# Wide products in three feed-forwards: high and low activations side by side in one product of 512 moving columns

## The chip, the cores and the metric

The kernel runs on one core of one Trainium2 chip. The metric is the time of one execution in microseconds (us) on the device, as the median of several runs. Five engines work side by side, each through its own list of instructions in order: TensorE (PE, with its weight loads as PEld), VectorE (DVE), ScalarE (ACT), GpSimd (POOL) and SyncE (SP), which here only issues the DMAs. They meet through semaphores.

## The reference

Two transformer blocks run one after the other on 256 tokens of width 1024. The first has a mixer (attention and a gated recurrence), a feed-forward with a convolution, and a gated embedding. The second has a SwiGLU feed-forward, a mixer with two attentions, and a second SwiGLU feed-forward. Vectors from a condition (`ada_w`) scale and shift the norms of the second block. What matters here are the three feed-forwards, all of inner width 2816:

```python
def conv_glu(h, w_gate, w_up, conv_w, conv_b, w_down):      # first feed-forward
    a = h @ w_gate
    u = h @ w_up
    ap = jnp.pad(a, ((0, 0), (pad, pad), (0, 0)))
    c = conv_b
    for j in range(CONV_WIDTH):                             # 3 taps along the tokens
        c = c + ap[:, j:j + S] * conv_w[j]
    return (jax.nn.gelu(c, approximate=False) * u) @ w_down

def swiglu(h, w1, w3, w2):                                  # second and third
    return (jax.nn.silu(h @ w1) * (h @ w3)) @ w2
```

All of it is in float32.

## The kernel before

**Three products for one.** A float32 product is made of three products in a reduced format (fp32r). Each weight chunk `raw` (128 partitions x 2048, 1 MB, from HBM) is rounded by ScalarE to `whi` (L498), and VectorE subtracts to get the rest, `wlo` (L962). The activations are split in the same way, into `hh` and `hl` for the input of a feed-forward, `oh` and `ol` for its hidden values. TensorE then adds `whi*hh`, `whi*hl` and `wlo*hh` in PSUM, each with 256 moving columns, the 256 tokens.

**Order of a step.** Each feed-forward (f = 0, 1, 2) handles its inner width in eleven chunks of 256: chunk 0 ahead of the loop, and then ten steps i = 0 to 9. On TensorE a step is the gate product of chunk i+1 (L1761, L1762, L1766, out `psX`), the up product of chunk i+1, and the down product of chunk i, which adds to `psA`. Gate and up have 48 products each: 32 with `whi`, then 16 with `wlo`. In f = 2 the down product runs the other way round (weights moving, 24 products of 512 columns, L1778 to L1780).

**What happens beside it.** ScalarE rounds the three weight chunks that come next, applies Gelu or Silu (L727) and rounds the hidden values to `oh` (L732). VectorE, in order: in f = 0 the three convolution taps of chunk i+1, read from PSUM (L1314 to L1316, two halves); `wlo` of the next gate; a piece of the condition product `ada` (L1330 to L1342); the product of activated gate and up, read from PSUM (`hidden`, L1350); `wlo` of the next up; in f = 1 a second piece of `ada`; `wlo` of the next down; and `ol` (`hidden_lo`, L1355). In f = 0 the `ada` piece comes behind the `wlo` of up; in f = 2 only the first three steps have one. GpSimd works only in the mixer and at the start.

**What sets the order around.** There is no scheduler: the order on each engine is the order of the code, and the waits are written out. The chunks go round in rings of three (`raw`, `whi`, `wlo`). ScalarE may round a chunk when TensorE has finished with the chunk three before it; the DMA of a chunk is issued when `wlo` of the chunk three before it is made. The down product of chunk i waits for `ol` of chunk i (`flo_ready`), and the up product of chunk i+1 for the hidden values of chunk i (`actf_ready`). The eight banks of PSUM are `psA` (four, sums of the down product) and `psX` (four: gate in bank 0, up in bank 1, bank 3 for means and the sums of `ada`).

Of the kernel before, what the change touches and what calls it, by code (L numbers as in the profile page):

```python
# [16 lines left out]
ALU = mybir.AluOpType  # L17
# [7 lines left out]
P = 128  # L25
# [108 lines left out]
def two_blocks(nc, A, out):  # L134
    with ExitStack() as ctx:
# [19 lines left out]
        hh = sb("hh", [KT, S], F32R)  # L155
        hl = sb("hl", [KT, S], F32R)
# [48 lines left out]
        accv = psA[:, :, :].rearrange("p a (b c) -> p (a b) c", b=2)  # L205

# [73 lines left out]
        ada_t, ada_parts = take(512), take(4 * 72)  # L280
        part_sum = adar[0].rearrange("p (a b) -> p a b", a=4)
# [203 lines left out]

        @block.scalar
        def _(act):
# [21 lines left out]
            def norm(m, need, shift, meanwhile=None, first=0):  # L509
# [203 lines left out]
            def gate_rows():  # L713

                for half in range(2):
                    act.wait_ge(sem("gate_rows"), half + 1)
                    a_.copy(grow[:, 512 * half:512 * half + 512], psX[:, 2 + half, :]).then_inc(sem("gate_rows_set"), 1)

            def ffn(b, f, before_last=None):

                def gate(i):
# [3 lines left out]
                    else:  # L725
                        act.wait_ge(sem("wt_used"), b + 3 * i + (1 if isinstance(i, int) and i == 0 else 0))
                    a_.activation(f_g, f_t if f == 0 else psW[:, 0, :].rearrange("p (a s) -> p a s", a=2),  # L727
                                  ACT.Gelu if f == 0 else ACT.Silu).then_inc(sem("ge_ready"), 1)
# [26 lines left out]
                gate(0)  # L755
# [188 lines left out]
        def _(dve):  # L944
# [355 lines left out]
            upp = psW[:, 1, :].rearrange("p (a s) -> p a s", a=2)  # L1300

            def conv(f, nb_, i, first):

                dve.wait_ge(sem("wt_used"), nb_ + 1 + 3 * i)
                gatep = psW[:, 2 if first and isinstance(i, int) and i == 0 else 0, :].rearrange("p (a s) -> p a s", a=2)
                if first:
                    dve.wait_ge(sem("ge_ready"), FSTEP * f + i + first)
# [1123 lines left out]
```

## Time and profile before

| what | value |
|---|---|
| median of 3 runs | 1021.03 us (1020.36 to 1022.39) |
| the profiled execution | 1020.48 us, with a span of 1018.7 us |
| TensorE busy | 981.2 us, 96% of the span |
| VectorE busy | 797.6 us, 78% |
| ScalarE busy | 497.8 us, 49% |
| GpSimd busy | 5.4 us, 1% |
| HBM | 199.9 MB, 196 GB/s over the span |

The span runs from the first to the last instruction; 1.8 us of the profiled execution lie outside it. A matmul's end is modelled and matmuls overlap, so what a product costs is read from the distance between starts, not from its duration. A share of busy time is a mean over stages with different limits: VectorE has 78% over the span, but much more in the first two feed-forwards. The three feed-forwards take roughly 200 to 388 us, 430 to 620 us and 830 to 1018 us of the span.

### The profile page before, as it was taken

What the parts mean: (1) busy time and instruction counts of PE and PEld (TensorE: products, weight loads), DVE (VectorE), ACT (ScalarE), POOL (GpSimd) and SP (SyncE); (2) the same over time, 40 slices, a digit from 0 to 9 for tenths busy, and PEclk for the clock granted to TensorE, in tenths of its full rate; (3) what the DMA queues carried; (4) which work ended last, traced back from release to release, by engine and by line L of the source; (5) the groups of instructions that cost most, each with busy time, mean ns of one, the idle gap of its engine ahead of it and who ended that gap; (6) DMA issues with size and microseconds to landing.
All of it is one profiled execution on the core that took longest, in us unless ns stands there. A gap on an engine that the chain in (4) does not pass through costs nothing.

```text
span 1018.7 us, 18607 instructions
## 1 busy us (share of the span) xinstructions
PE 981.2 (96%) x7472; PEld 932.4 (92%) x7475; DVE 797.6 (78%) x1194; ACT 497.8 (49%) x595; POOL 5.4 (1%) x7
## 2 busy tenths in 40 slices
PE   6989979999999999999999998999999999999998
PEld 6989847899999999999999998988889999999997
DVE  6797984799989888799888888888975758644545
ACT  4788265543343445643434345646565563434341
POOL 1000000000000000000000000000000000000000
PEclk9989999999999999999999999999999999999999
DMA  7753321477777757379988875544333547756541
GB/s 237 233 178 124 125 83 56 161 239 243 252 259 235 252 202 248 125 259 329 322 313 293 312 247 125 172 159 125 124 125 124 179 152 236 255 170 196 175 165 42
DMA packets 163165, 199.92 MB, mean 196 GB/s; under 512 B 13232, under 2 KB 138154, under 8 KB 163114
## 3 DMA queue, kind: packets, MB, share of 16 engines
q1 hardware_dynamic: 163114, 199.20, 59.7%
q8 instruction: 37, 0.61, 0.2%
q14 instruction: 14, 0.11, 0.0%
HBM read 198.13 MB, written 1.05 MB: 196 GB/s over the span
## 4 chain that ended last, share of the span: by engine, by line
PE 67%; DVE 19%; ACT 5%; issue 4%; SPq 2%; DMA 2%; DVEq 0%; ACTq 0%
PE psX L1761 11%; PE psX L1766 11%; PE psX L1762 11%; DVE wlo L962 4%; PE psA L1761 3%; PE psA L1766 3%; PE psA L1762 3%; ACT whi L498 2%; PE psX L1771 2%; PE psX L1818 2%; PE psX L1772 2%; PE psX L1773 2%; PE psA L1778 2%; PE psA L1779 2%; PE psA L1780 2%
## 5 line engine op out<-in xcount | busy, mean ns | idle before, releaser
L962 DVE TENSOR_TENSOR wlo<-raw,whi 128x2048 fp32r<-128x2048 f32 x151 | 345.1, 2287 | 105.5 <-ACT whi L498 104.2
L498 ACT CAST whi<-raw 128x2048 fp32r<-128x2048 f32 x150 | 285.5, 1906 | 285.2 <-PE psX L1766 161.0
L1761 PE MATMUL psX<-hh,whi 128*128 128x256 f32 x1200 | 293.7, 286 | 1.0 <-ACT scr L599 1.0
L1762 PE MATMUL psX<-hl,whi 128*128 128x256 f32 x1200 | 292.0, 284 | 0.0
L1761 PEld LDWEIGHTS psX<-hh,whi 128*128 128x128 f32 x1200 | 231.1, 193 | 2.5 <-ACT scr L599 1.2
L1762 PEld LDWEIGHTS psX<-hl,whi 128*128 128x128 f32 x1200 | 231.5, 193 | 0.6 <-issue 0.2
L1766 PE MATMUL psX<-hh,wlo 128*128 128x256 f32 x1200 | 156.2, 283 | 0.0
L1766 PEld LDWEIGHTS psX<-hh,wlo 128*128 128x128 f32 x1200 | 149.4, 192 | 0.0
L1332 DVE SCALAR_TENSOR_TENSOR adacc<-scr,small,adacc 128x256 f32<-128x256 f32 (+1 forms) x175 | 105.4, 602 | 6.8 <-DMA scr<-in_ada_w 0.9
L1761 PE MATMUL psA<-oh,whi 128*128 128x256 f32 x320 | 77.7, 284 | 0.0
L1762 PE MATMUL psA<-ol,whi 128*128 128x256 f32 x320 | 77.7, 283 | 0.0
L1762 PEld LDWEIGHTS psA<-ol,whi 128*128 128x128 f32 x320 | 61.6, 192 | 0.0
L1761 PEld LDWEIGHTS psA<-oh,whi 128*128 128x128 f32 x320 | 61.5, 192 | 0.0
L1771 PE MATMUL psX<-hh,whi 128*128 128x256 f32 x200 | 60.2, 301 | 0.0
L1772 PE MATMUL psX<-hl,whi 128*128 128x256 f32 x200 | 56.6, 283 | 0.0
L1773 PE MATMUL psX<-hh,wlo 128*128 128x256 f32 x200 | 56.6, 283 | 0.0
L1808 PE MATMUL psX<-hh,whi 128*128 128x256 f32 x160 | 39.3, 287 | 5.1 <-ACT hh L525 3.4
L1766 PE MATMUL psA<-oh,wlo 128*128 128x256 f32 x320 | 41.7, 283 | 0.0
L1771 PEld LDWEIGHTS psX<-hh,whi 128*128 128x128 f32 x200 | 38.2, 191 | 3.1 <-issue 3.0
L1766 PEld LDWEIGHTS psA<-oh,wlo 128*128 128x128 f32 x320 | 39.8, 192 | 0.0
L1772 PEld LDWEIGHTS psX<-hl,whi 128*128 128x128 f32 x200 | 38.3, 191 | 1.2 <-issue 1.2
L1809 PE MATMUL psX<-hh,wlo 128*128 128x256 f32 x160 | 38.7, 283 | 0.0
(362 smaller groups left out, 1568.7 us busy)
## 6 DMA issues: line engine op xcount, KB each, us to landing
raw<-in_ffn_w SPq DMA_DIRECT2D x66, 1024.0 KB, 5.3
scr<-in_ada_w SPq DMA_DIRECT2D x36, 1024.0 KB, 7.4
raw<-in_w_in SPq DMA_DIRECT2D x33, 1024.0 KB, 5.4
raw<-in_w_ffn_gate SPq DMA_DIRECT2D x11, 1024.0 KB, 5.3
raw<-in_w_ffn_up SPq DMA_DIRECT2D x11, 1024.0 KB, 5.5
raw<-in_w_ffn_down SPq DMA_DIRECT2D x11, 1024.0 KB, 4.9
raw<-in_w_out SPq DMA_DIRECT2D x8, 1024.0 KB, 5.1
raw<-in_w_ple_gate SPq DMA_DIRECT2D x4, 1024.0 KB, 5.8
```

The costliest lines, as they stand in the source:

```text
L498: a_.copy(whi[b % 3][:, :], raw[b % 3][:, :]).then_inc(sem("hi_ready"), 1)
L962: v_.tensor_tensor(wlo[b % 3][:, :], raw[b % 3][:, :], whi[b % 3][:, :].bitcast(F32), ALU.subtract).then_inc(sem("lo_ready"), 1)
L1332: ins = v_.scalar_tensor_tensor(acc, w[:, k, :], c, acc, ALU.mult, ALU.add)
L1761: pe.matmul(dst, wh, xh, start=start, stop=False, skip_group_check=True)
L1762: pe.matmul(dst, wh, xl, start=False, stop=False, skip_group_check=True)
L1766: return pe.matmul(dst, w(kview(wlo[b % 3], kk)), xh, start=False, stop=stop, skip_group_check=True)
L1771: pe.matmul(dst, wh, xh, start=start, stop=False, skip_group_check=True)
L1772: pe.matmul(dst, wh, xl, start=False, stop=False, skip_group_check=True)
L1773: return pe.matmul(dst, wl, xh, start=False, stop=stop, skip_group_check=True)
L1778: pe.matmul(dst, xh, wh, start=start, stop=False, skip_group_check=True)
L1808: pe.matmul(dst, wh[:, k, P * t:P * t + P], hh[:, k, :], start=(k == 0 and t == 0), stop=False, skip_group_check=True)
L1809: pe.matmul(dst, wl[:, k, P * t:P * t + P], hh[:, k, :], start=False, stop=False, skip_group_check=True)
```

## The change

**Tiles.** `hh` and `hl` become the two halves of one tile `hboth`, so that for each k the 256 high and the 256 low columns lie side by side.

**TensorE.** In the steps of the feed-forwards `gemm_wide` takes the place of `gemm`: one product of `whi` with 512 moving columns, high and low, in place of two with 256. The result fills a bank, `whi*hh` (plus `wlo*hh`, as before with 256 columns) in its first half and `whi*hl` in its second, which have yet to be added. Gate fills banks 0 and 1 of `psX`, up banks 2 and 3. Chunk 0 is made as before, but in banks 2 and 3. The next gate product waits for ScalarE's copy of the last one (`gate_read`).

**The halves.** ScalarE copies each pair of banks to SBUF (`read_wide`, 128 x 1024), and GpSimd adds the halves (`hidden_step`: `gate_sum`, `up_sum`). GpSimd also takes the product of activated gate and up from VectorE. Convolution and Silu read GpSimd's sum.

**Moved for the banks.** Means and the last sum of `ada` go to bank 0, and in f = 2 that sum (`ada_fold`) runs behind the last up product. The half gate and the eight `gdiag` instructions on VectorE move behind the last step.

```diff
-        hh = sb("hh", [KT, S], F32R)
-        hl = sb("hl", [KT, S], F32R)
+        hboth = sb("hboth", [KT, 2, S], F32R)
+        hh, hl = hboth[:, :, 0, :], hboth[:, :, 1, :]
...
+            def hidden_step(f, i):                                       # GpSimd
+                done = (FSTEP - 1) * f + i + 1
+                pool.wait_ge(sem("gate_read"), done)
+                pool.wait_ge(sem("ge_ready"), FSTEP * f + i + 1)
+                nc.gpsimd.tensor_tensor(f_sum, *halves(f_gate), ALU.add).then_inc(sem("gate_sum"), 1)
+                pool.wait_ge(sem("up_read"), done)
+                nc.gpsimd.tensor_tensor(f_up, *halves(f_two), ALU.add).then_inc(sem("up_sum"), 1)
+                pool.wait_ge(sem("up_sum"), done)
+                pool.wait_ge(sem("ge_ready"), FSTEP * f + i + 2)
+                pool.wait_ge(sem("flo_ready"), FSTEP * f + i + 1)
+                nc.gpsimd.tensor_tensor(f_a, f_g, f_up, ALU.mult).then_inc(sem("actf_ready"), 1)
...
+                def read_wide(i, n, dst, done):                          # ScalarE
+                    act.wait_ge(sem("wt_used"), b + 3 * i + (4 if n == UP else 3))
+                    a_.copy(dst.rearrange("p a s -> p (a s)"), psX[:, 2 * n:2 * n + 2, :].rearrange("p a s -> p (a s)")).then_inc(sem(done), 1)
...
                 def step(i):
+                    read_wide(i, GATE, f_gate, "gate_read")
                     hi(b + 5, i)
                     act.wait_ge(sem("actf_ready"), FSTEP * f + i + 1)
                     gate(i + 1)
+                    read_wide(i, UP, f_two, "up_read")
...
             def conv(f, nb_, i, first):                                  # VectorE
                 if first:
-                    dve.wait_ge(sem("ge_ready"), FSTEP * f + i + first)
+                    dve.wait_ge(sem("gate_sum"), (FSTEP - 1) * f + i + 1)
+                    gatep = f_sum
...
                 piece(f, i, 0)
-                hidden(f, b + 3, i, 1)
...
+                step(f, b, FSTEP - 2)
                 if f == 2:
                     half_gate(f)
                     for k in range(KT):
                         v_.tensor_scalar(gdiag[...], ident, modT[...], None, ALU.mult).then_inc(sem("gate_diag"), 1)
-                step(f, b, FSTEP - 2)
...
+            def gemm_wide(b, n, i):                                      # TensorE
+                have_hi(b, i)
+                for t in range(2):
+                    for k in range(KT):
+                        pe.matmul(psX[:, 2 * n + t, :], kview(whi[b % 3], KT)[:, k, P * t:P * t + P],
+                                  hboth[:, k, :, :].rearrange("p x s -> p (x s)"), start=(k == 0), stop=False, skip_group_check=True)
+                have(b, i)
+                for t in range(2):
+                    for k in range(KT):
+                        ins = low1(psX[:, 2 * n + t, 0:S], b, KT, lambda w: w[:, k, P * t:P * t + P], hh[:, k, :], k == KT - 1)
+                ins.then_inc(sem("wt_used"), 1)
...
-                        pe.wait_ge(sem("ge_ready" if f else "conv_ready"), FSTEP * f + i + 1)
-                    gemm(b + 2, psW[:, 2 if f == 0 and isinstance(i, int) and i == 0 else 0, :], hh, hl, i)
+                        pe.wait_ge(sem("gate_read"), (FSTEP - 1) * f + i)
+                    gemm_wide(b + 2, GATE, i)
                     pe.wait_ge(sem("actf_ready"), FSTEP * f + i + 1)
-                    gemm(b + 3, psW[:, 1, :], hh, hl, i)
+                    gemm_wide(b + 3, UP, i)
+                    if f == 2 and isinstance(i, int) and i == FSTEP - 2:
+                        pe.wait_ge(sem("gate_read"), (FSTEP - 1) * f + i + 1)
+                        ada_fold(f)
                     down(b + 4, i, f, 1)
```

Line numbers differ between the two kernels: L962 and L1000 are the same line (`wlo`), as are L1332 and L1372 (`ada`), L1355 and L1395 (`ol`).

On TensorE, this is the end of a gate product with `whi`, its `wlo` part and the start of the up product, in a step of the first feed-forward before:

```order
L1761 MATMUL psX<-hh,whi 128x256
L1762 MATMUL psX<-hl,whi 128x256
L1753 REGISTER_ALU
L1766 MATMUL psX<-hh,wlo 128x256 x16
L1761 MATMUL psX<-hh,whi 128x256
L1762 MATMUL psX<-hl,whi 128x256
```

The same place in the changed kernel, from the start of the gate product on:

```order
L1840 MATMUL psX<-hboth,whi 128x512 x16
L1792 REGISTER_ALU
L1805 MATMUL psX<-hboth,wlo 128x256 x16
L2172 REGISTER_ALU
L1840 MATMUL psX<-hboth,whi 128x512 x16
```

Sixteen products of 512 columns stand where there were sixteen pairs of 256.

On VectorE, this is a step of the first feed-forward before, from the last tap of the convolution on:

```order
L1316 SCALAR_TENSOR_TENSOR scr<-psX,colsA,scr 128x255
L962 TENSOR_TENSOR wlo<-raw,whi 128x2048
L1350 TENSOR_TENSOR scr<-scr,psX 128x512
L962 TENSOR_TENSOR wlo<-raw,whi 128x2048
L1330 TENSOR_SCALAR adacc<-scr,small 128x256
L1332 SCALAR_TENSOR_TENSOR adacc<-scr,small,adacc 128x256 x7
L1339 STREAM_TRANSPOSE scr<-adacc 128x256
L1342 TENSOR_REDUCE scr<-scr 128x8
L962 TENSOR_TENSOR wlo<-raw,whi 128x2048
L1355 TENSOR_TENSOR ol<-scr,oh 128x512
```

The same stretch in the changed kernel:

```order
L1356 SCALAR_TENSOR_TENSOR scr<-scr,colsA 128x255
L1000 TENSOR_TENSOR wlo<-raw,whi 128x2048 x2
L1370 TENSOR_SCALAR adacc<-scr,small 128x256
L1372 SCALAR_TENSOR_TENSOR adacc<-scr,small,adacc 128x256 x7
L1379 STREAM_TRANSPOSE scr<-adacc 128x256
L1382 TENSOR_REDUCE scr<-scr 128x8
L1000 TENSOR_TENSOR wlo<-raw,whi 128x2048
L1395 TENSOR_TENSOR ol<-scr,oh 128x512
```

The product of 512 (L1350) is gone, and the convolution's gate input is now in SBUF (`scr`) in place of `psX`. On GpSimd the list of before ends at the MEMSET, and in the changed kernel a loop for each feed-forward follows it (its waits stand in brackets):

```order
L487 MEMSET nb 64x4x256
L506 UNCONDITIONAL_BRANCH
L506 ISA
L497 ISA
L497 TENSOR_TENSOR scr<-scr 128x512 [waits ge_ready,gate_read]
L499 TENSOR_TENSOR scr<-scr 128x512 [waits up_read]
L501 REGISTER_ALU [waits up_sum]
L503 TENSOR_TENSOR scr<-scr 128x512 [waits flo_ready,ge_ready]
L506 REGISTER_ALU
L506 COMPARE_AND_BRANCH
```

Each step has three instructions on GpSimd, all with two inputs in SBUF.

## Rows read from the trace of the kernel before

**Rows 1.** Stretches: length; PE, PEld, DVE, ACT, POOL busy (count); PE clock; DMA share; GB/s.

```profile
277.48:294.76 17.28, 17.28 (x146) 17.28 (x146) 16.03 (x23) 6.88 (x5) 0.00 (x0) 1.00 0.75 249
520.00:537.28 17.28, 17.28 (x147) 17.28 (x146) 14.95 (x16) 6.73 (x5) 0.00 (x0) 1.00 0.89 308
904.20:921.20 17.00, 17.00 (x121) 16.02 (x120) 8.19 (x6) 6.73 (x5) 0.00 (x0) 1.00 0.57 185
```

**Rows 2.** Timeline, TensorE, third feed-forward: start, duration, instruction.

```profile
905.37 0.39 PE L1780 MATMUL psA<-whi,ol 128*128 128x512 f32 x1
905.59 0.28 PE L1761 MATMUL psX<-hh,whi 128*128 128x256 f32 x1
905.71 0.28 PE L1762 MATMUL psX<-hl,whi 128*128 128x256 f32 x1
```

**Rows 3.** Timeline, VectorE, one step of the first feed-forward.

```profile
256.67 0.34 DVE L1330 TENSOR_SCALAR adacc<-scr,small 128x256 f32<-128x256 f32 x1
...
261.64 2.28 DVE L962 TENSOR_TENSOR wlo<-raw,whi 128x2048 fp32r<-128x2048 f32 x1
263.84 0.68 DVE L1355 TENSOR_TENSOR ol<-scr,oh 128x512 fp32r<-128x512 f32 x1
264.44 0.54 DVE L1314 TENSOR_SCALAR scr<-psX,colsA 128x256 f32<-128x256 f32 x1
...
267.89 2.28 DVE L962 TENSOR_TENSOR wlo<-raw,whi 128x2048 fp32r<-128x2048 f32 x1
270.09 0.68 DVE L1350 TENSOR_TENSOR scr<-scr,psX 128x512 f32<-128x512 f32 x1
...
272.89 0.35 DVE L1330 TENSOR_SCALAR adacc<-scr,small 128x256 f32<-128x256 f32 x1
```

**Rows 4.** Timeline, VectorE, first feed-forward: taps of chunks 1 and 10, first sum.

```profile
216.07 0.54 DVE L1314 TENSOR_SCALAR scr<-psX,colsA 128x256 f32<-128x256 f32 x1
...
366.24 0.54 DVE L1314 TENSOR_SCALAR scr<-psX,colsA 128x256 f32<-128x256 f32 x1
...
379.83 1.07 DVE L1443 TENSOR_TENSOR xT<-xT,psA 128x256 f32<-128x256 f32 x3
```

**Rows 5.** Timeline, VectorE, second feed-forward; in brackets the idle time before.

```profile
448.00 2.29 DVE L962 TENSOR_TENSOR wlo<-raw,whi 128x2048 fp32r<-128x2048 f32 x1
...
513.84 2.29 DVE L962 TENSOR_TENSOR wlo<-raw,whi 128x2048 fp32r<-128x2048 f32 x1 [1.82 <-ACT whi L498]
...
518.81 0.68 DVE L1350 TENSOR_TENSOR scr<-scr,psX 128x512 f32<-128x512 f32 x1
519.61 2.29 DVE L962 TENSOR_TENSOR wlo<-raw,whi 128x2048 fp32r<-128x2048 f32 x1
...
600.29 2.29 DVE L962 TENSOR_TENSOR wlo<-raw,whi 128x2048 fp32r<-128x2048 f32 x1 [1.88 <-ACT whi L498]
```

**Rows 6.** Groups of VectorE in 469.6 to 590 us: busy, mean ns, idle before.

```profile
L1339 DVE STREAM_TRANSPOSE scr<-adacc 128x512 f32<-128x512 f32 x7 | 5.0, 712 | 0.2
L1342 DVE TENSOR_REDUCE scr<-scr 128x512 f32 x7 | 4.8, 686 | 1.0
```

**Rows 7.** Timeline, VectorE and GpSimd at the start, and GpSimd's MEMSET group.

```profile
12.43 2.28 DVE L962 TENSOR_TENSOR wlo<-raw,whi 128x2048 fp32r<-128x2048 f32 x1
13.16 3.30 POOL L481 CAST whi<-raw 128x2048 fp32r<-128x2048 f32 x1 [12.71 <-DMA raw<-in_w_in]
L484 POOL MEMSET nb<- 64x1024 f32 x2 | 1.9, 958 | 94.3 <-DVE scr L1111 94.3
```

**Rows 8.** Groups of ScalarE: a copy of 1024 from PSUM, and `oh`.

```profile
L940 ACT COPY scr<-psA 128x1024 f32<-128x1024 f32 x2 | 1.9, 1018 | 0.0
L732 ACT CAST oh<-scr 128x512 fp32r<-128x512 f32 x33 | 20.3, 616 | 14.5 <-DVE scr L1350 14.5
```

**Rows 9.** Timeline, VectorE and TensorE, end of the third feed-forward.

```profile
995.84 1.66 DVE L1429 TENSOR_SCALAR scr<-con,modT 128x128 f32<-128x128 f32 x8
1002.21 0.69 DVE L1350 TENSOR_TENSOR scr<-scr,psX 128x512 f32<-128x512 f32 x1 [1.47 <-PE psX L1766]
1007.47 1.88 PE L2135 MATMUL psX<-scr,ones 128*128 128x512 f32 x4
```

More of the change, by code:

```diff
@@ L280, in two_blocks @@
         ada_t, ada_parts = take(512), take(4 * 72)
+        f_gate, f_two = take(4, S), take(4, S)
+        f_up, f_sum = take(2, S), take(2, S)
         part_sum = adar[0].rearrange("p (a b) -> p a b", a=4)
@@ L484, in _, with halves @@
                 nc.gpsimd.memset(kblk[64 * (1 - m):64 * (1 - m) + 64, :, m, :], 0.0).then_inc(sem("kblk_zero"), 1)
+            def halves(x):
+                return (x[:, at:4:2, :] for at in range(2))
+            def hidden_step(f, i):
[9 more added lines that the diff above has]
+                nc.gpsimd.tensor_tensor(f_a, f_g, f_up, ALU.mult).then_inc(sem("actf_ready"), 1)
+            for f in range(3):
+                with pool.Fori(0, FSTEP - 1) as i:
+                    hidden_step(f, i)
         @block.scalar
@@ L716, in gate_rows, with first_gate @@
                     act.wait_ge(sem("gate_rows"), half + 1)
-                    a_.copy(grow[:, 512 * half:512 * half + 512], psX[:, 2 + half, :]).then_inc(sem("gate_rows_set"), 1)
+                    a_.copy(grow[:, 512 * half:512 * half + 512], psX[:, half, :]).then_inc(sem("gate_rows_set"), 1)
             def ffn(b, f, before_last=None):
+                def first_gate():
+                    if f == 0:
+                        act.wait_ge(sem("conv_ready"), 1)
+                    else:
+                        act.wait_ge(sem("wt_used"), b + 1)
+                    a_.activation(f_g, f_t if f == 0 else psX[:, 2, :].rearrange("p (a s) -> p a s", a=2),
+                                  ACT.Gelu if f == 0 else ACT.Silu).then_inc(sem("ge_ready"), 1)
                 def gate(i):
@@ L754, in ffn @@
                     hi(b + 3)
-                gate(0)
+                first_gate()
                 if f:
@@ L1297, in _ @@
             v_.tensor_tensor(xT[:, 7, :], xT[:, 7, :], psW[:, 1, 0:S], ALU.add).then_inc(sem("x_ready"), 1)
[L1300 removed]
+            upp = psX[:, 3, :].rearrange("p (a s) -> p a s", a=2)
             def conv(f, nb_, i, first):
[L1304 to L1305 removed]
                 if first:
[L1307 removed]
+                    dve.wait_ge(sem("gate_sum"), (FSTEP - 1) * f + i + 1)
+                    gatep = f_sum
+                else:
+                    dve.wait_ge(sem("wt_used"), nb_ + 1 + 3 * i)
+                    gatep = psX[:, 2, :].rearrange("p (a s) -> p a s", a=2)
                 for t in range(2):
@@ L1342, in ada_piece, with first_hidden @@
                     v_.tensor_reduce(dst, ada_t[:, 0:n].rearrange("p (b k) -> p b k", k=32), AXX, ALU.add).then_inc(sem("ada_part"), 1)
-            def hidden(f, nb_, i, first):
-                dve.wait_ge(sem("wt_used"), nb_ + 1 + 3 * i)
-                dve.wait_ge(sem("ge_ready"), FSTEP * f + 1 + i + first)
-                if f > 0 or first:
-                    dve.wait_ge(sem("flo_ready"), FSTEP * f + i + first)
+            def first_hidden(f, nb_):
+                dve.wait_ge(sem("wt_used"), nb_ + 1)
+                dve.wait_ge(sem("ge_ready"), FSTEP * f + 1)
+                if f > 0:
+                    dve.wait_ge(sem("flo_ready"), FSTEP * f)
                 v_.tensor_tensor(f_a, f_g, upp, ALU.mult).then_inc(sem("actf_ready"), 1)
@@ L1406, in ffn @@
                 lo(b + 3)
-                hidden(f, b + 1, 0, 0)
+                first_hidden(f, b + 1)
                 if f:
@@ L2134, in ffn @@
                     for half in range(2):
-                        pe.matmul(psX[:, 2 + half, :], ones[:, :], gdiag[:, half, :], start=True, stop=True).then_inc(sem("gate_rows"), 1)
+                        pe.matmul(psX[:, half, :], ones[:, :], gdiag[:, half, :], start=True, stop=True).then_inc(sem("gate_rows"), 1)
                 have(b + 32)
@@ L2187, in _ @@
             gain_means(range(4, KT - 2))
+            pe.wait_ge(sem("pg_sig"), 4)
             for k in range(KT):
```

22 lines of the change are left out of this document (10 added, 12 removed).

## The prediction

> **What bounds the kernel now.** I read the stretches first, one step of each feed-forward. TensorE is busy in all of each stretch: a step of the first two takes 17.28 us, of the third 17.00 us [rows 1]. VectorE stands close behind it in the first (16.03 us) and in the second (14.95 us), and far behind in the third (8.19 us). ScalarE has 6.9 us in each, GpSimd nothing. So TensorE sets the end, and VectorE has little room in two of the three.
>
> The timeline of VectorE then says how little. In the first feed-forward it goes from one instruction to the next without a pause, 16.22 us from one `ada` piece to the next (256.67 to 272.89) [rows 3]; it starts late and catches up about 1 us a step. In the second it pauses 1.82 us a step for ScalarE [rows 5]. These two numbers decide the case, since the change takes work from TensorE and puts work on an engine that shares something with VectorE.
>
> **TensorE, the gain.** A step of the first feed-forward has 144 products of 256 columns: 17.28 / 144 = 0.120 us each. A step of the third has 96 of these and 24 of 512 columns: (17.00 - 96 x 0.120) / 24 = 0.228 us each. The timeline shows the same distances, 0.22 and 0.12 us [rows 2]. A pair of 256 costs 0.240 us and a wide product 0.228, so the change saves 0.012 us on each of 32 pairs a step: 0.4 us a step, 4 us in ten steps, 12 us in the three feed-forwards. That is all it can win on TensorE, whose step becomes 16.9 us in the first two.
>
> **ScalarE.** It gets two copies of 1024 columns from PSUM a step, 1.02 us each by the nearest row [rows 8]: 8.9 us busy in 16.9 us [rows 1]. Its slack covers them in the loop. The next gate product waits for the copy of the last one, but an up and a down product (11 us) lie between. At the end of a feed-forward nothing covers them (below).
>
> **VectorE, its own list.** From the step in rows 3: `ada` 4.97 us (256.67 to 261.64), `wlo` 2.20, `ol` 0.60, taps 3.45 (264.44 to 267.89), `wlo` 2.20, `hidden` 0.60, `wlo` 2.20. `hidden` goes. The first tap of each half now reads SBUF, where the same kind of instruction takes 0.34 us for 256 columns against 0.54 from PSUM: another 0.4 us. So 16.22 - 0.6 - 0.4 = 15.2 us. In the second feed-forward 17.28 - 1.82 = 15.46 us, less 0.80 for `hidden` (518.81 to 519.61): 14.7 us [rows 5]. Both are under 16.9, if GpSimd leaves VectorE alone.
>
> **GpSimd's three instructions, the unknown.** The trace has no two-input instruction on GpSimd. The nearest row is the CAST of 2048 columns at the start: from 13.16 us, 3.30 us long, to 16.46 [rows 7]. It begins in the midst of a `wlo` on VectorE, which reads two tensors in SBUF, holds until 14.71, and takes its usual 2.28 us. GpSimd's MEMSET writes 1024 columns in 0.96 us, so 2048 in 1.9. From 14.71 to the end of the CAST are 1.75 us. I read this as taking turns: the CAST waited for the `wlo` and then ran 1.75 us, 0.85 ns a column. The other reading is that it ran beside the `wlo` at 1.6 ns a column. I take the first, because it agrees with the MEMSET, and because both engines reading at once should have left a mark on the `wlo`.
>
> The Trainium skill states it so ("SBUF — State Buffer", Who interferes with whom): GpSimd has no port of its own but shares VectorE's second one, a VectorE instruction with two inputs in SBUF needs it against a GpSimd instruction that reads SBUF, and the first to start holds it while the other stands still. Rows 7 agree as far as they go. By that rule the change is slower, as forecast here; without it, it is faster.
>
> An instruction with two inputs of 512 columns then takes 2 x 512 x 0.85 ns = 0.87 us, with a start of some 0.15 us (on VectorE 512 columns take 0.68 and 2048 take 2.28, which leaves 0.15 at zero columns) 1.0 us. Ends: one stream without a start, 0.45 us; both streams at the 1.6 ns of the other reading, 1.8 us. I take 1.0. The Trainium skill ("GPSIMD Engine Reference", Performance versus the Vector engine) measures 4497 ns for an add of 2048; a quarter is an estimate of 1.12 us, and by it the sum below would end near 1044.
>
> **First feed-forward.** Of VectorE's list only the transpose and the reduction read a single tensor in the same way; `wlo`, `ol`, the `ada` chain and now the taps read two or hold the port, so GpSimd's 3.0 us come on top: 15.2 + 3.0 + 0.1 for the signals = 18.3 us a step, more than TensorE's 16.9. VectorE becomes the bound, and TensorE waits for `ol` ahead of the down product, with gate and up of the next chunk already done. The taps of chunk 1 start at 216.07 before, and 1.0 later now, since a gate sum falls into the `ada` chain. Those of chunk 10 start at 217.1 + 9 x 18.3 = 381.8, against 366.24 [rows 4]. From there to the first sum into xT it is 13.6 us before, and after: taps 3.05, `wlo` 2.20, two GpSimd instructions 2.1, `oh` 0.62 [rows 8], `ol` 0.60, `ada` 4.97 = 13.5. The feed-forward ends 15.5 us later.
>
> **Second.** 14.7 + 3.0 = 17.7 us a step. About 1.4 us of it are transpose and reduction [rows 6], beside which GpSimd can run: 8% of its time, so 17.4. From 448.00 on nine steps end at 604.6, against 600.29 [rows 5]: 4.3 us later.
>
> **Third.** VectorE has 8 us of room; the 4 us of TensorE are won. But behind the last up product stand the copy 1.02, two instructions on GpSimd 2.0, `oh` 0.62, `ol` 0.69 and `gdiag` 1.66 [rows 3, 8, 9], 6.0 us, where `gdiag` was done ahead of it. TensorE has 5.3 us of down product in front of the products that need it (1002.2 to 1007.47): 0.7 us lost, 3.3 us won.
>
> **Sum.** +15.5 + 4.3 - 3.3 = +16.5 us on the profiled execution of 1020.48 (its span of 1018.7 and 1.8 us around it, which stay): 1037.0 us. That execution is 0.5 us under the median of the runs, which is too little to move the forecast.
>
> **Rivals.**
> 1. *The two engines don't hinder each other.* For it: the CAST may have run beside the `wlo` from 13.16 on, and its row can't tell the two apart by itself. Then TensorE bounds all three. The ends of the first two lose some: `ada`'s last piece stands behind `ol`, which comes 2.1 us later after up (copy and two instructions of 1.0 in place of one of 0.7). So -1.9, -1.9 and -3.3: 1013.4 us. With 1.8 us an instruction, which is what an unhindered CAST would mean, the three ends give nearly all of it back: -0.3, -0.3, -1.7, 1018.2. I put it at 1015. This is the faster side.
> 2. *They take turns and GpSimd is slow*, 1.8 us an instruction. First: 15.2 + 5.4 = 20.6 us a step, the taps of chunk 10 at 403, +37. Second: 14.7 + 5.4 - 0.4 = 19.7, +25. Third -1. About 1081 us. Against it: the CAST would then have taken 3.3 us behind the `wlo` and ended at 18.0, not 16.46.
> 3. *A wide product costs what two narrow ones do.* Then nothing is won. Under turns VectorE bounds the first two all the same and only the third changes: 1041 us; without turns the longer ends alone remain: 1024 us. Against it stand the 0.228 us, though there weights move and activations stay.
>
> The line between faster and slower lies in the first feed-forward: 15.2 us plus what GpSimd takes from VectorE, against 17.28. From 2.1 us a step on, 0.7 an instruction, that part is lost.
>
> **How the numbers follow.** The forecast 0.57, rival 1 0.31, rival 2 0.06, rival 3 0.06. The likeliest is 1037; its own range is 1024 (0.85 us an instruction) to 1052 (1.25). Taking in rival 1, the range is 1012 to 1050; some 0.15 is left out, most of it above. A measurement of this kernel can tell about 0.2% (2 us) from no change. Faster holds rival 1 but for its upper end, and a little of the forecast at its lower end: 0.31. Slower is most of the forecast with rivals 2 and 3: 0.64. Within 0.2%: 0.05.
>
> **What would show each step.** Wide products 0.227 us apart, and 1.02 us for ScalarE's copies. GpSimd's three instructions 1.0 us each where nothing stands in their way, longer or begun late where a `wlo` runs. On VectorE, in the first feed-forward, `wlo` and `ada` instructions longer than 2.28 and 0.49 us, or pauses of about 1 us between them, and a step of 18.3 us without idle time from ScalarE. On TensorE, gaps ahead of the down products of the first two feed-forwards, and none in the third. The forecast is wrong if VectorE's instructions keep their times and distances while GpSimd works beside them: then steps of 16.9 us follow, and rival 1. It is wrong in its size if the turns are there but an instruction takes under 0.8 us.

## The result, and the profile after

| | before | after |
|---|---|---|
| median, same chip | 1020.7 us (1020.36 to 1022.39, 4 runs) | 1042.9 us (1042.31 to 1043.19, 4 runs) |
| ratio, 95% interval | | 1.0211, 1.0199 to 1.0224 |
| span of the profiled execution | 1018.7 us | 1040.5 us |
| busy, TensorE / VectorE / ScalarE / GpSimd | 981.2 us (TensorE) | 979.1 / 828.3 / 553.3 / 157.4 us |

The change makes the kernel 2.1% slower; 1037.0 us was forecast. In the chain of waits VectorE now holds 39% (19% before), TensorE 34% (67% before).

The stretches of one step, first, second and third feed-forward, answer to [rows 1] and have its columns:

```profile
299.60:318.40 18.80, 17.11 (x114) 15.65 (x113) 16.52 (x21) 8.59 (x7) 6.27 (x4) 1.00 0.69 224
504.18:521.15 16.97, 16.97 (x114) 15.66 (x113) 16.58 (x16) 8.61 (x8) 4.52 (x4) 1.00 0.90 309
1002.62:1019.20 16.58, 16.58 (x90) 14.35 (x89) 8.38 (x5) 8.62 (x8) 3.89 (x3) 1.00 0.19 67
```

The first step has grown from 17.28 to 18.80 us, and TensorE idles in it (17.11 of 18.80). The second has fallen to 16.97 us with TensorE and VectorE level, the third to 16.58 us with room on VectorE.

VectorE in the step of the first feed-forward, which answers to [rows 3]: start, duration, instruction, and in brackets the idle time before it with what ended it.

```profile
299.60 1.39 DVE L1370 TENSOR_SCALAR adacc<-scr,small 128x256 f32<-128x256 f32 x1
301.02 4.69 DVE L1372 SCALAR_TENSOR_TENSOR adacc<-scr,small,adacc 128x256 f32<-128x256 f32 x7
...
316.19 2.29 DVE L1000 TENSOR_TENSOR wlo<-raw,whi 128x2048 fp32r<-128x2048 f32 x1 [1.21 <-ACT whi L521]
318.40 1.38 DVE L1370 TENSOR_SCALAR adacc<-scr,small 128x256 f32<-128x256 f32 x1
```

GpSimd beside it, the same view:

```profile
297.56 3.27 POOL L503 TENSOR_TENSOR scr<-scr 128x512 f32<-128x512 f32 x1 [0.22 <-POOL scr L499]
303.61 1.29 POOL L497 TENSOR_TENSOR scr<-scr 128x512 f32<-128x512 f32 x1 [2.78 <-ACT scr L764]
314.43 1.71 POOL L499 TENSOR_TENSOR scr<-scr 128x512 f32<-128x512 f32 x1 [9.52 <-ACT scr L764]
316.36 3.27 POOL L503 TENSOR_TENSOR scr<-scr 128x512 f32<-128x512 f32 x1 [0.22 <-POOL scr L499]
```

Read the two together. The product (L503) is issued at 316.36, when a `wlo` has just begun, and takes 3.27 us: it stands still until the `wlo` is over (some 318.4) and then runs 1.3 us, to 319.63. The first `ada` instruction comes at 318.40, finds the product running, and takes 1.38 us where it took 0.34 [rows 3]. In the step before, the gate sum (L497, 303.61) takes its plain 1.29 us and the seven `ada` instructions beside it (301.02) stretch from 3.61 us (before, at 257.05) to 4.69 us. Whichever of the two starts first goes through, and the other is late by about what is left. In the third feed-forward this happens too (the `wlo` at 1008.18 takes 3.19 us beside a product of GpSimd at 1007.94), but VectorE has room there.

What this comes to over the whole run, groups of instructions by line and shape (busy time, mean ns of one). VectorE:

```profile
L1000 DVE TENSOR_TENSOR wlo<-raw,whi 128x2048 fp32r<-128x2048 f32 x151 | 356.4, 2362 | 107.0 <-ACT whi L521 106.6
L1372 DVE SCALAR_TENSOR_TENSOR adacc<-scr,small,adacc 128x512 f32<-128x512 f32 x77 | 67.7, 879 | 3.4 <-DMA scr<-in_ada_w 1.1
L1372 DVE SCALAR_TENSOR_TENSOR adacc<-scr,small,adacc 128x256 f32<-128x256 f32 x98 | 55.1, 562 | 3.5
L1370 DVE TENSOR_SCALAR adacc<-scr,small 128x512 f32<-128x512 f32 x11 | 15.7, 1425 | 0.0
L1370 DVE TENSOR_SCALAR adacc<-scr,small 128x256 f32<-128x256 f32 x14 | 15.3, 1093 | 2.3 <-DMA scr<-in_ada_w 2.3
```

The same five groups before:

```profile
L962 DVE TENSOR_TENSOR wlo<-raw,whi 128x2048 fp32r<-128x2048 f32 x151 | 345.1, 2287 | 105.5 <-ACT whi L498 104.2
L1332 DVE SCALAR_TENSOR_TENSOR adacc<-scr,small,adacc 128x512 f32<-128x512 f32 x77 | 57.8, 751 | 3.3 <-DMA scr<-in_ada_w 0.9
L1332 DVE SCALAR_TENSOR_TENSOR adacc<-scr,small,adacc 128x256 f32<-128x256 f32 x98 | 47.5, 485 | 3.5
L1330 DVE TENSOR_SCALAR adacc<-scr,small 128x512 f32<-128x512 f32 x11 | 5.3, 480 | 0.0
L1330 DVE TENSOR_SCALAR adacc<-scr,small 128x256 f32<-128x256 f32 x14 | 4.9, 348 | 3.5 <-DMA scr<-in_ada_w 3.4
```

These instructions of VectorE, unchanged in number and size, take 49.6 us more. GpSimd's three, thirty times each, take 1.46 us (L497), 1.68 us (L499) and 1.95 us (L503) on average, where one that nothing holds up takes 1.29 us.

The ends of the first two feed-forwards on VectorE, which answer to [rows 4, 5]:

```profile
384.71 0.41 DVE L1354 TENSOR_SCALAR scr<-scr,colsA 128x256 f32<-128x256 f32 x1
...
398.50 1.07 DVE L1482 TENSOR_TENSOR xT<-xT,psA 128x256 f32<-128x256 f32 x3
400.57 0.42 DVE L1482 TENSOR_TENSOR xT<-xT,psA 128x256 f32<-128x256 f32 x1 [1.00 <-PE psA L1812]
...
468.06 2.29 DVE L1000 TENSOR_TENSOR wlo<-raw,whi 128x2048 fp32r<-128x2048 f32 x1
...
620.74 2.28 DVE L1000 TENSOR_TENSOR wlo<-raw,whi 128x2048 fp32r<-128x2048 f32 x1
...
635.04 0.88 DVE L1484 SCALAR_TENSOR_TENSOR xT<-psA,modT,xT 128x256 f32<-128x256 f32 x2
...
856.56 2.29 DVE L1000 TENSOR_TENSOR wlo<-raw,whi 128x2048 fp32r<-128x2048 f32 x1 [2.47 <-ACT whi L521]
...
1032.70 0.69 DVE L1436 TENSOR_TENSOR scr<-psA,scr 128x512 f32<-128x512 f32 x1 [3.56 <-PE psA L1819]
```

Each of these against the same instruction before: taps of chunk 10 +18.5 us, first sum +18.7, start of the second loop +20.1, its last `wlo` +20.5, the sums behind it +22.3 (612.73 before), first `wlo` of the third +24.0 (832.56 before), first output row +21.8 (1010.87 before). So the first feed-forward costs 20 us, the second 4 with its ends, and the third gives 2 back.

One more thing happens at the end of the first feed-forward, on TensorE. It stands still for 2.97 us there, until the last `ol`:

```profile
393.88 0.36 PE L1810 MATMUL psA<-oh,whi 128*128 128x256 f32 x1 [2.97 <-DVE ol L1395]
```

Soon after that its granted clock falls to 0.50, the lower of its two levels (1.2 GHz). This is the stretch of its last products, in the columns of [rows 1]:

```profile
398.60:401.00 2.40, 2.37 (x18) 2.32 (x19) 1.40 (x5) 1.08 (x3) 0.00 (x0) 0.50 0.02 7
```

The products stand 0.21 us apart in it, in place of 0.12, and the sum at 400.57 waits 1.00 us for them. At the end of the second feed-forward TensorE stands still for 1.61 and 3.93 us, and from 634.50 to 637.20 us its granted clock is 0.50 again. In the kernel before the clock is 1.00 at both places.

### The profile page after: what moved, and what is told of

Same layout as the page of the kernel before. It is cut to its first block, busy times and chain, and to the rows that moved or that the text cites. A ratio compares the mean times of both kernels' runs of the same rounds, so it can differ in the third digit from the quotient of the medians.

```text
span 1040.5 us, 17036 instructions
## 1 busy us (share of the span) xinstructions
PE 979.1 (94%) x6512; PEld 887.9 (85%) x6515; DVE 828.3 (80%) x1164; ACT 553.3 (53%) x655; POOL 157.4 (15%) x97
## 4 chain that ended last, share of the span: by engine, by line
DVE 39%; PE 34%; issue 14%; ACT 7%; DMA 3%; SPq 2%; DVEq 1%; POOL 1%; ACTq 0%; POOLq 0%
DVE adacc L1372 10%; PE psX L1840 7%; DVE wlo L1000 7%; PE psX L1805 4%; ACT whi L521 3%; DVE adacc L1370 3%; PE psX L1810 2%; PE psX L1811 2%; PE psX L1812 2%; PE psA L1817 2%; PE psA L1818 2%; PE psA L1819 2%; PE psX L1860 1%; PE psX L1920 1%; DVE ol L1395 1%
## 5 line engine op out<-in xcount | busy, mean ns | idle before, releaser
L1000 DVE TENSOR_TENSOR wlo<-raw,whi 128x2048 fp32r<-128x2048 f32 x151 | 356.4, 2362 | 107.0 <-ACT whi L521 106.6
L1840 PE MATMUL psX<-hboth,whi 128*128 128x512 f32 x960 | 229.0, 391 | 0.0
L1840 PEld LDWEIGHTS psX<-hboth,whi 128*128 128x128 f32 x960 | 177.0, 188 | 34.9
L1805 PEld LDWEIGHTS psX<-hboth,wlo 128*128 128x128 f32 x1200 | 153.0, 191 | 4.7
L1805 PE MATMUL psX<-hboth,wlo 128*128 128x256 f32 x1200 | 155.7, 283 | 0.0
L497 POOL TENSOR_TENSOR scr<-scr 128x512 f32<-128x512 f32 x30 | 43.8, 1459 | 584.6 <-ACT scr L764 584.6
L1372 DVE SCALAR_TENSOR_TENSOR adacc<-scr,small,adacc 128x256 f32<-128x256 f32 (+1 forms) x175 | 122.8, 702 | 6.9 <-DMA scr<-in_ada_w 1.1
L764 ACT COPY scr<-psX 128x1024 f32<-128x1024 f32 x60 | 60.7, 1012 | 112.9 <-PE psX L1805 112.9
L499 POOL TENSOR_TENSOR scr<-scr 128x512 f32<-128x512 f32 x30 | 50.3, 1676 | 169.8 <-ACT scr L764 169.8
L1810 PE MATMUL psX<-hboth,whi 128*128 128x256 f32 x200 | 60.2, 301 | 0.0
L1800 PE MATMUL psX<-hboth,whi 128*128 128x256 f32 x240 | 59.4, 288 | 0.2 <-DVE scr L1542 0.2
L503 POOL TENSOR_TENSOR scr<-scr 128x512 f32<-128x512 f32 x30 | 58.4, 1946 | 6.6 <-POOL scr L499 6.6
L1801 PE MATMUL psX<-hboth,whi 128*128 128x256 f32 x240 | 58.2, 283 | 0.0
L759 ACT ACTIVATE scr<-scr 128x512 f32<-128x512 f32 x30 | 19.0, 634 | 73.0 <-DVE scr L1356 70.5
L1811 PE MATMUL psX<-hboth,whi 128*128 128x256 f32 x200 | 56.5, 283 | 0.0
L1812 PE MATMUL psX<-hboth,wlo 128*128 128x256 f32 x200 | 56.5, 282 | 0.0
L1800 PEld LDWEIGHTS psX<-hboth,whi 128*128 128x128 f32 x240 | 46.0, 192 | 1.3 <-DVE scr L1542 1.0
```

Of the source, the lines that this page charges most:

```text
L503: nc.gpsimd.tensor_tensor(f_a, f_g, f_up, ALU.mult).then_inc(sem("actf_ready"), 1)
L764: a_.copy(dst.rearrange("p a s -> p (a s)"), psX[:, 2 * n:2 * n + 2, :].rearrange("p a s -> p (a s)")).then_inc(sem(done), 1)
L1000: v_.tensor_tensor(wlo[b % 3][:, :], raw[b % 3][:, :], whi[b % 3][:, :].bitcast(F32), ALU.subtract).then_inc(sem("lo_ready"), 1)
L1372: ins = v_.scalar_tensor_tensor(acc, w[:, k, :], c, acc, ALU.mult, ALU.add)
L1800: pe.matmul(dst, wh, xh, start=start, stop=False, skip_group_check=True)
L1801: pe.matmul(dst, wh, xl, start=False, stop=False, skip_group_check=True)
```

## The experiments

Theory: GpSimd's instructions and VectorE's take turns at SBUF, and this makes VectorE the bound. Rivals: the sums come late (copy, sum, product one behind the other), and TensorE waits for them whoever is hindered; or a wait for ScalarE does it; or the wide products win nothing. Every ratio is to the kernel before on the same chip, whose median was 1018.2 to 1018.5 us there.

### GpSimd additions beside the kernel before

```diff
+ for f, b in enumerate((FFN1, FFN2, FFN3)):
+     with pool.Fori(0, FSTEP - 1) as i:
+         for n in range(3):
+             pool.wait_ge(sem("wt_used"), b + (3 if n == 0 else 4) + 3 * i)
+             ...
+             nc.gpsimd.tensor_tensor(pad, pad, pad, ALU.add)   # 128x512, a tile of its own
```

> The kernel before, unchanged in its own work, with three GpSimd additions of 128x512 (both inputs in SBUF, on a tile of their own) in each of the thirty steps of the feed-forwards: one when the gate product is done, two when the up product is done. No engine waits for them. Theory (GpSimd and VectorE take turns at SBUF, and VectorE becomes the bound in the first feed-forward): the additions take 1.3 us where nothing stands in their way and up to 3.3 us; some 2 to 3.9 us of them a step come on top of VectorE's 16.2 us in the first feed-forward, so its step goes from 17.28 us to 18.2 to 20 us; in the second 15.5 + 2.4 = 17.9 us; in the third nothing. 1030 to 1046 us, I say 1037. Rival (the lateness of the sums, copy and GpSimd one behind the other, makes the change slower, and not the turns): nothing waits for these additions, so 1020.7 us.

Measured: 1029.3 us, ratio 1.0115 (1.0098 to 1.0132). No engine waits for these additions, and the kernel is some 11 us slower. VectorE in a step of its first feed-forward:

```profile
265.18 0.53 DVE L1324 TENSOR_SCALAR scr<-psX,colsA 128x256 f32<-128x256 f32 x1
265.86 0.48 DVE L1325 SCALAR_TENSOR_TENSOR scr<-psX,colsA,scr 128x255 f32<-128x255 f32 x1
...
277.11 2.78 DVE L972 TENSOR_TENSOR wlo<-raw,whi 128x2048 fp32r<-128x2048 f32 x1
```

and GpSimd's additions there:

```profile
265.11 2.16 POOL L494 TENSOR_TENSOR pad<-pad 128x512 f32<-128x512 f32 x2 [4.55 <-PE psX L1776]
276.70 1.04 POOL L494 TENSOR_TENSOR pad<-pad 128x512 f32<-128x512 f32 x1 [9.43 <-PE psX L1776]
```

The additions at 265.11 run beside the taps, which take one input from PSUM, and neither is slower. The one at 276.70 is still running when the `wlo` starts at 277.11, and the `wlo` takes 2.78 us. So turns exist without the change, and instructions that take an input from PSUM are outside them.

The time is below the theory's 1037 us (and just below its range), and the step that it expected, 18.2 to 20 us, did not come: late in the loop of the first feed-forward it stays at TensorE's 17.28 us. Two of the three additions fall mostly on the taps from PSUM, which the change has replaced by taps from SBUF, and VectorE's list of 16.2 us grows only by what two `wlo` take longer (2.78 and 2.83 us). What is lost is 3 us in the first feed-forward (180.3 us from its first tap to its first sum, 177.2 before) and 6 us in the second (238.6 us between the first sums of the two, 232.9 before). So this run shows the turns, but not VectorE as the bound.

### The same time of GpSimd in writes, beside the kernel before

```diff
-             nc.gpsimd.tensor_tensor(pad, pad, pad, ALU.add)
+             nc.gpsimd.memset(pad[:, :], 0.0)          # 896 columns, 0.85 us
+             nc.gpsimd.memset(pad[:, 0:480], 0.0)      # 0.50 us
```

> The kernel before with GpSimd busy for about as long, at the same places, by instructions that only write: two memsets of 896 and 480 columns (about 0.84 and 0.45 us) where the other kernel has an addition. Nobody waits for them. Theory (turns are taken by instructions of GpSimd that read two inputs against those of VectorE that do; a write alone doesn't stand in the way): 1020.7 us, VectorE's instructions keep their times. If any work of GpSimd holds VectorE up, by its writes or by being active at all: as long as with the additions, about 1037 us.

Measured: 1018.3 us, ratio 0.9998 (0.9988 to 1.0007). GpSimd is busy for 122 us in it, more than with the additions (105 us), and the time does not move. VectorE's instructions with two inputs keep theirs: `wlo` 2287 ns on average, the `ada` chain 485 and 751 ns. So it is GpSimd's reads that hold these up. One kind is held up by writes too, the TENSOR_SCALAR from SBUF to SBUF, which takes 0.48 us with 512 columns by itself:

```profile
446.62 1.03 DVE L1342 TENSOR_SCALAR adacc<-scr,small 128x512 f32<-128x512 f32 x1
```

```profile
446.52 0.85 POOL L494 MEMSET pad<- 128x896 f32 x1
```

Few memsets fall on such an instruction (the eleven of 512 columns take 556 ns on average, 480 before), which is too little to show in the time.

### The changed kernel with writes in place of the sums

```diff
- nc.gpsimd.tensor_tensor(f_sum, *halves(f_gate), ALU.add)
+ nc.gpsimd.memset(pad[:, :], 0.0)                    # 896 columns
+ nc.gpsimd.memset(f_sum, 0.0)
  (the up sum and the product in the same way; GpSimd's loop written out)
```

> The changed kernel with each of GpSimd's three instructions a step replaced by memsets of about the same length (896 columns on a tile of their own, then 512 on the destination), with all its waits and signals as they are; sums and product are left out. Theory (turns): the same lateness, but nothing taken from VectorE: a step of the first feed-forward falls from 18.8 us to about 17 us (its own 15.2 us and 1.2 us of waiting for ScalarE, against TensorE's 16.9), 1014 to 1022 us in all. Rival (lateness): 1042.9 us, as the changed kernel.

Measured: 1016.2 us, ratio 0.9982 (0.9973 to 0.9992). VectorE and GpSimd in a step of the first feed-forward, timeline:

```profile
301.35 2.29 DVE L1008 TENSOR_TENSOR wlo<-raw,whi 128x2048 fp32r<-128x2048 f32 x1 [1.21 <-ACT whi L529]
303.56 0.35 DVE L1378 TENSOR_SCALAR adacc<-scr,small 128x256 f32<-128x256 f32 x1
303.94 3.61 DVE L1380 SCALAR_TENSOR_TENSOR adacc<-scr,small,adacc 128x256 f32<-128x256 f32 x7
```

```profile
299.57 0.85 POOL L504 MEMSET pad<- 128x896 f32 x1 [6.72 <-ACT scr L772]
300.36 0.53 POOL L505 MEMSET scr<- 128x512 f32 x1
300.94 0.85 POOL L510 MEMSET pad<- 128x896 f32 x1
301.73 0.53 POOL L511 MEMSET scr<- 128x512 f32 x1
```

Each link of the chain of sums is 1.4 us long, a little more than an unhindered addition of the changed kernel, behind the same copies, waits and signals: the lateness that the sums have by themselves is there in full. But the writes in place of the product run beside a `wlo` (301.35) without delay to either, and the `ada` instructions keep 0.35 and 3.61 us. The step is 16.67 us (303.56 to 320.23), near the 17 expected, and the 1.21 us of waiting for ScalarE are still in it. Against the changed kernel 2.3% are gone, some 23 us: 19 us from the first tap to the first sum of the first feed-forward (176.9 us against 195.9) and 5 us between the first sums of the first and second (231.3 against 236.5). The rival of lateness is refuted as the main cause.

### GpSimd on an eighth of the columns

```diff
- return (x[:, at:4:2, :] for at in range(2))
+ return (x[:, at:4:2, 0:32] for at in range(2))
  (destinations and the product cut to 0:32 likewise)
```

> The changed kernel with GpSimd's three instructions on 32 of 256 columns of each half (the rest of the sums and of the product is left out), copies and signals as they are. It shows what GpSimd's own time costs in all, by whichever way. Theory (turns): an instruction of about 0.3 us takes at most 0.9 us a step from VectorE; first feed-forward about 17 us a step, second 16.9, third 16.6: 1011 to 1019 us, I say 1014. Rival (ScalarE's copies and the order on ScalarE make it late, GpSimd's time matters little): above 1030 us.

Measured: 1012.5 us, ratio 0.9947 (0.9930 to 0.9964), 1.5 us under the value expected, within its range. An instruction of GpSimd takes 0.40 to 0.58 us here, against 1.4 us for the writes. That part of the lateness is worth about the difference to the writes, 0.35% or 3.6 us; the turns are worth about the 23 us. And with GpSimd all but gone the change wins 0.53%, 5.4 us, of the 12 us that TensorE could win.

### The wide products undone

```diff
- pe.matmul(psX[:, 2 * n + t, :], w, hboth[:, k, :, :], ...)
+ for x in range(2):
+     pe.matmul(psX[:, 2 * n + t, S * x:S * x + S], w, hboth[:, k, x, :], ...)
```

> The changed kernel with each wide product of 512 columns undone into two of 256, into the same halves of the same banks; copies, sums and order stay. It shows what the wide products themselves win. Theory (0.012 us a pair, 0.4 us a step, where TensorE sets the pace): the first feed-forward is set by VectorE at 18.8 us a step and does not change; the second has TensorE and VectorE level at 17.0 us and goes to 17.3 us, +3 us; the third goes from 16.6 to 17.0 us a step, +4 us. So +7 us against the changed kernel, 2.8% over the kernel before. Rival (a wide product costs what two narrow ones do): 2.1% over the kernel before, as the changed kernel.

Measured: ratio 1.0272 (1.0247 to 1.0296), 0.6% over the changed kernel. From TensorE's clearing of `psA` to the first sum the first feed-forward takes 208.0 us (the changed kernel 208.4), from there to the second's first sum it is 239.9 (236.5), and from there to the first output row, with the mixer, 402.3 (397.7): nothing, 3.4 and 4.6 us, where nothing, 3 and 4 were expected. So a wide product does win its 0.4 us a step, and in the first feed-forward it can't be seen.

### ScalarE's rounding of the up weights moved ahead of Gelu

```diff
+ if f == 0 and not isinstance(i, int):
+     hi(b + 6, i)
  gate(i + 1)
  read_wide(i, UP, f_two, "up_read")
```

> The changed kernel with one ScalarE instruction of the first feed-forward moved: the rounding of the next up weights goes ahead of Gelu and of the copy of the up product, where VectorE waits 1.2 us a step for it in the changed kernel. Theory 1 (turns alone set the first feed-forward; that pause lets GpSimd's up sum run unhindered): without the pause the same work of GpSimd meets VectorE's instructions, the step stays above 18 us, and the gain is at most 6 us of 22: 1.6 to 2.1% over the kernel before. Theory 2 (the pause for ScalarE is a loss of its own, beside the turns): the step falls by the 1.2 us to 17.6 us, 12 us less, about 1.0% over the kernel before.

Measured: ratio 1.0193 (1.0175 to 1.0212), which overlaps the changed kernel's interval. VectorE in its first feed-forward:

```profile
308.98 5.58 DVE L1004 TENSOR_TENSOR wlo<-raw,whi 128x2048 fp32r<-128x2048 f32 x2
314.49 1.38 DVE L1374 TENSOR_SCALAR adacc<-scr,small 128x256 f32<-128x256 f32 x1
315.90 4.53 DVE L1376 SCALAR_TENSOR_TENSOR adacc<-scr,small,adacc 128x256 f32<-128x256 f32 x7
...
332.93 1.38 DVE L1374 TENSOR_SCALAR adacc<-scr,small 128x256 f32<-128x256 f32 x1
```

The pause of 1.21 us is gone, but two `wlo` now take 5.58 us where two took 4.5: the up sum, which ran in the pause, meets a `wlo`. The step is 18.44 us (314.49 to 332.93). The pause was worth 0.4 us, not 1.2, since it had been covering GpSimd's work: without it VectorE loses 3.1 us a step to GpSimd (1.1 on the `wlo`, 1.0 and 0.9 on `ada`), with it 2.1.

### Wide in the third feed-forward alone, sums on VectorE from PSUM

```diff
- a_.copy(dst, psX[:, 2 * n:2 * n + 2, :])             # 1024 columns
+ a_.copy(dst, psX[:, 2 * n:2 * n + 2, S:2 * S])       # the low halves
+ v_.tensor_tensor(f_sum, psX[:, 0:2, 0:S], f_gate[:, 0:2, :], ALU.add)
+ v_.tensor_tensor(f_up, psX[:, 2:4, 0:S], f_two[:, 0:2, :], ALU.add)
+ v_.tensor_tensor(f_a, f_g, f_up, ALU.mult)
  (feed-forwards one and two as in the kernel before)
```

> Wide products in the third feed-forward alone, without GpSimd: ScalarE copies only the low half (512 columns), VectorE adds it to the high half in PSUM and multiplies; gdiag stands between the product and the last ol, beside ScalarE's rounding. The first two feed-forwards are those of the kernel before. Theory: VectorE has 8 us of room in a step of the third, 0.6 us for each sum are hidden, and 0.4 us a step are won: -4 us, 0.4% under the kernel before. Rival (the longer end, copy, sum, product, oh, ol, eats it): -1 to 0 us.

Measured: 1014.3 us, ratio 0.9964 (0.9954 to 0.9975), -3.6 us as expected: faster than both kernels. Its last step on VectorE:

```profile
995.77 0.69 DVE L1389 TENSOR_TENSOR scr<-psX,scr 128x512 f32<-128x512 f32 x1 [1.46 <-ACT scr L750]
...
997.51 1.66 DVE L1443 TENSOR_SCALAR scr<-con,modT 128x128 f32<-128x128 f32 x8
999.08 0.69 DVE L1400 TENSOR_TENSOR ol<-scr,oh 128x512 fp32r<-128x512 f32 x1
```

`gdiag` (L1443) stands in the time in which ScalarE rounds the hidden values, and the end from the sum to the last `ol` is over in 4 us, ahead of the products that need it.

### Wide in all three, and in the second and third, sums on VectorE

The edit is the same, for all three feed-forwards in one kernel and for the second and third in another.

> The changed kernel in all three feed-forwards with GpSimd left out: ScalarE copies the low halves (512 columns), VectorE adds them to the high halves in PSUM and makes the product itself. Theory (turns, not VectorE's own work, make the changed kernel slower): VectorE's list is 16.2 - 0.4 + 2 x 0.6 = 17.0 us in the first (against 16.9 on TensorE), 16.7 us in the second, so -1 us, -2 us and -4 us: 0.7% under the kernel before. Rival (VectorE has no room for any further work, whoever hinders it; each us on it costs a us, and ScalarE's pauses come on top): first 17.0 + 1.2 us a step, +9 us, second +3, third -4: 0.8% over the kernel before.

Measured: ratio 1.0057 (1.0037 to 1.0077). The theory's gain is refuted; the rival's 0.8% lies just above the interval. VectorE, first feed-forward:

```profile
307.10 0.68 DVE L1389 TENSOR_TENSOR scr<-psX,scr 128x512 f32<-128x512 f32 x1
307.98 0.69 DVE L1395 TENSOR_TENSOR scr<-scr 128x512 f32<-128x512 f32 x1 [0.19 <-DVE scr L1389]
...
310.79 0.35 DVE L1358 TENSOR_SCALAR adacc<-scr,small 128x256 f32<-128x256 f32 x1
...
318.57 0.68 DVE L1383 TENSOR_TENSOR scr<-psX,scr 128x512 f32<-128x512 f32 x1
319.52 0.41 DVE L1342 TENSOR_SCALAR scr<-scr,colsA 128x256 f32<-128x256 f32 x1 [0.27 <-DVE scr L1383]
...
328.62 0.35 DVE L1358 TENSOR_SCALAR adacc<-scr,small 128x256 f32<-128x256 f32 x1
```

The step is 17.83 us, without a pause for another engine, and every instruction has its old length: no turns, but no room either. A sum costs 0.9 us, not 0.6, because what follows waits for its result (318.57 to 319.52, 307.10 to 307.98). The first feed-forward takes 186.2 us from its first tap to its first sum, 9 us more than before, as the rival said, but for another reason than it gave: there are no pauses for ScalarE.

> Wide products in the second and the third feed-forward, sums on VectorE from PSUM as in the two runs before, no GpSimd; the first feed-forward is that of the kernel before. Theory (with VectorE making the sums itself, a step of the second is 16.7 us by VectorE's own list, which was measured at 16.66 us with all three wide, against 17.28 us before): the loop of the second wins up to 6 us, the third 4 us; 0.6 to 0.9% under the kernel before. Rival (what the loop of the second wins is given back at its ends, where VectorE comes late to the last sums: with all three wide the second took 233.4 us from sum to sum, before 232.9): no more than the third alone gives, 0.4% under the kernel before.

Measured: 1014.8 us, ratio 0.9959 (0.9945 to 0.9972), which can't be told from the third alone. From sum to sum the second takes 231.8 us (third alone: 232.9), and from there to the first output row 395.6 (394.1): it wins 1.1 us and gives 1.5 back behind it. The 6 us of the loop never came: from the first `ada` piece of the second to the last it is 165.5 us (third alone: 167.4). The 17.28 us a step hold late in the loop only; with the sums a step is 16.65 us from the second on, where the kernel before has VectorE at 15.05, 16.17 and 15.16 us in the first three. So the rival was right in the total, and the steady step was the wrong measure of the loop.

## Why the prediction was right, step by step

The mechanism held: GpSimd and VectorE take turns, VectorE becomes the bound of the first feed-forward, and the third wins. The second loses, but not in the place that was forecast. The time was 1042.9 us against 1037.0, inside the forecast's own range. That it came so near is in part luck, since wrong sizes cancel. The terms:

- **TensorE's gain, 0.4 us a step.** Right: the third's step went from 17.00 to 16.58 us, and with the products undone the third and the second lost it again.
- **ScalarE's copies, 1.02 us, covered in the loop.** The size is right. That they hide was not all true: in the first feed-forward the up copy and the Gelu stand ahead of the rounding of the up weights, and VectorE waits 1.21 us a step for that. This was read nowhere in the profile of before, where ScalarE has slack. The run that removed the pause won 0.4 us a step of it at most.
- **GpSimd's instruction, 1.0 us.** Mis-sized: 1.29 us where nothing stands in its way (303.61). It is the step of the sum that failed most plainly; from the CAST [rows 7] the columns were priced at 0.85 ns an input, and two inputs of 512 take more. The estimate of 1.12 us from the Trainium skill ("GPSIMD Engine Reference", Performance versus the Vector engine) is nearer and also too low.
- **All of GpSimd's time comes on top of VectorE's.** Too much: in the first feed-forward 3.9 us of GpSimd cost VectorE 2.1 us a step (1.38 - 0.34 and 4.69 - 3.61), since the up sum fell into the pause for ScalarE and the product waited out a `wlo` without harm to it. In the second 1.0, 1.0 and 0.4 us (1.52, 3.31 and 2.65 us for instructions that took 0.48, 2.33 and 2.28).
- **First feed-forward, 18.3 us a step and +15.5 us.** Measured 18.80 us late in the loop, 18.6 on average between the taps of chunks 1 (217.15, as forecast) and 10 (384.71, 381.8 forecast): own list 15.5 (15.2 forecast: a tap from SBUF took 0.41 us, not 0.34), turns 2.1, pause 1.2; no row stands behind the 0.1 us for the signals. Too large a share for the turns and a pause left out nearly cancel, which is luck. Behind the loop 13.8 us to the first sum, as worked out (13.5); what the working missed is that TensorE's last products then start late and run at the lower clock (granted 0.50; the sum at 400.57 waits 1.00 us), another 1.4 us.
- **Second, 17.4 us a step and +4.3 us.** The loop cost only +0.4 us at 16.97 us a step. But its ends cost 1.9 us before the sums (the `ada` pieces there meet GpSimd as well) and 1.7 us between the sums and the third feed-forward; 1.0 us of that is again the sums' wait for TensorE at a granted clock of 0.50, the rest was not traced. The total fits the forecast, the place does not: that the total fits is luck.
- **Third, -3.3 us.** -2.2 us. The loop won its 4; the end lost more than 0.7, since from the copy to the end of `gdiag` it is 7.2 us (1021.90 to 1029.15) in place of 6.0: two instructions of GpSimd of 1.29 us, and `modT`'s two small instructions that were not counted.

Of the rivals, the first (no turns) was priced well: it had a gain of 2.3 to 7.1 us, and with GpSimd's reads taken out the kernel is 1.8 us faster than before on the same chip, and with most of GpSimd's time taken out 5.4 us. It fell because the turns are there. The second (1.8 us an instruction) fell by the 1.29 us, the third (no gain from wide products) by its own run.

Two numbers of the prediction do not follow from its own working, and nothing hangs on them. By the steps of the sum, 0.85 us an instruction gives some 1029 us as the lower end of the forecast's range, not 1024. And in the third rival the longer ends alone (2.1, 2.1 and 0.7 us) give 1025.4 us, not 1024.

## What to carry to other kernels

Work for an idle engine has two prices: how late its result comes, and what it takes from the neighbour with which it takes turns; here these were about 4 and 23 us. The second does not stand in the idle engine's own rows. Look for it in the unchanged instructions of the other engine, whose mean durations move. Before such a change, read the room that the neighbour has in each stage: with the sums on GpSimd the wide products lost 20 us where VectorE was back to back and won 2 where it had 8 us of room, and there they won 4 when VectorE made the sums itself. Look also at what the bound engine does once it has to wait: TensorE's granted clock fell to half at the two ends where it stood still.

## What the runs showed of the hardware

- GpSimd's instructions with two inputs in SBUF hold up VectorE's with two inputs in SBUF (`wlo` 2.28 us to as much as 3.30, the seven `ada` instructions 3.61 to 4.69) and its TENSOR_SCALAR from SBUF to SBUF (0.34 to 1.39 us), and are held up by a `wlo` (3.27 us for 1.29). Taps that read PSUM are outside this (0.53 and 0.48 us with and without). Memsets of GpSimd do not hold up instructions with two inputs (`wlo` 2287 ns on average in all 151, as before), but they hold up a TENSOR_SCALAR from SBUF to SBUF (0.48 to 1.03 us). The Trainium skill ("SBUF — State Buffer", Who interferes with whom) has all of these; the runs agree with it.
- VectorE's transposes and reductions of the `ada` piece run beside GpSimd's additions, and neither is longer (0.71 and 0.69 us beside 1.30 at 463.83 and 514.97 us of the changed kernel).
- An addition of 512 columns on GpSimd took 1.04 us where both inputs and the output are the same columns of one tile, and 1.29 us where they are not. Whether the inputs or the output make the difference was not tried.
- TensorE's granted clock fell from 1.00 to 0.50 at the ends of the first two feed-forwards of the changed kernel, where it had stood still for 2.97 us, and for 1.61 and 3.93 us. Its products of 256 columns were then 0.21 us apart, and 0.12 at 1.00. In the loop of the first, where it idles 1.7 us a step, the clock stayed at 1.00.
